# Two of the four complex sums per channel tile moved from GpSimd to VectorE, and GpSimd's splits reordered

### What does this kernel compute?

```python
def bidir_fft_conv(u, h_f, h_b, skip):
    L = u.shape[1]
    filt = jnp.concatenate([h_f, jnp.zeros((1, h_f.shape[1]), jnp.float32),
                            jnp.flip(h_b[1:], axis=0)], axis=0)
    U = jnp.fft.rfft(u.astype(jnp.float32), n=2 * L, axis=1)
    F = jnp.fft.rfft(filt, n=2 * L, axis=0)
    y = jnp.fft.irfft(U * F[None], n=2 * L, axis=1)[:, :L]
    return (y + u.astype(jnp.float32) * skip).astype(u.dtype)

def hyena_mixer(u_raw, conv_fn, conv_w, conv_b, w1, b1, w2, b2, w3, b3, w4, freq, skip):
    u = conv_fn(u_raw, conv_w, conv_b)
    x0, x1, v = jnp.split(u, 3, axis=-1)
    h_f, h_b = hyena_filters(u.shape[1], w1, b1, w2, b2, w3, b3, w4, freq)
    return x0 * bidir_fft_conv(x1 * v, h_f, h_b, skip)
```

### What was edited?

The complex parts of the rounds 2 and 3 (`r >= 2`) are computed by VectorE right behind the round's four products; GpSimd keeps rounds 0 and 1. So GpSimd's split of V's weights follows round 1's parts. GpSimd's `low_taps(ct, 1)` now comes before `fold_taps(ct, 2)`. On VectorE `sum_blocks(ct-1, 0)` moves from behind the products of round 2 to behind `weigh_taps(ct, 0)`.

```diff
             def complex_parts(ct, r):
                 blocks, half = round_of(r)
-                pool.wait_ge(S["prod"], 4 * (ROUNDS * ct + r + 1))
+                rr = ROUNDS * ct + r
+                pool.wait_ge(S["prod"], 4 * (rr + 1))
                 fp, fq = (F[:, 4 * blocks:4 * blocks + 4, 2 * half + n] for n in range(2))
-                add(fq, fq, fp, "pq_done")
-                add(fp, pa, pb, "pq_done", ALU.subtract)
+                pool.tensor_tensor(fq, fq, fp, ALU.add).then_inc(S["pq_done"], 1)
+                pool.wait_ge(S["pq_done"], 2 * rr + 1)
+                pool.tensor_tensor(fp, pa, pb, ALU.subtract).then_inc(S["pq_done"], 1)
...
             split(W_AT[(1, X1)])
+            low_taps(0, 1)
             fold_taps(0, 2)
-            low_taps(0, 1)
             low_taps(0, 2)
             for ct in range(1, KT):
                 split(W_AT[(ct - 1, X0)])
                 complex_parts(ct - 1, 0)
                 complex_parts(ct - 1, 1)
-                complex_parts(ct - 1, 2)
                 split(W_AT[(ct, V)])
-                complex_parts(ct - 1, 3)
                 fold_taps(ct, 0)
                 low_taps(ct, 0)
                 fold_taps(ct, 1)
                 split(W_AT[(ct - 1, ZH)])
+                low_taps(ct, 1)
                 fold_taps(ct, 2)
-                low_taps(ct, 1)
                 low_taps(ct, 2)
...
             complex_parts(KT - 1, 1)
-            complex_parts(KT - 1, 2)
-            complex_parts(KT - 1, 3)
...
                 dve.tensor_tensor(fq, up, fq, ALU.mult).then_inc(S["prod"], 1)
+                if r >= 2:
+                    dve.wait_ge(S["prod"], 4 * rr + 4)
+                    dve.tensor_tensor(fq, fq, fp, ALU.add).then_inc(S["pq_done"], 1)
+                    dve.wait_ge(S["pq_done"], 2 * rr + 1)
+                    dve.tensor_tensor(fp, pa, pb, ALU.subtract).then_inc(S["pq_done"], 1)
...
                 products(ct - 1, 2)
-                sum_blocks(ct - 1, 0)
                 convolve((ct, X1, 3))
                 products(ct - 1, 3)
                 weigh_taps(ct, 0)
+                sum_blocks(ct - 1, 0)
                 convolve((ct - 1, X0, 0))
```

### What did one profiled run look like?

The page is one execution under the profiler, slowest core; times in us unless marked ns, Lnnn a source line. Parts: engine busy times, 40 slices in busy tenths (PEclk is TensorE's granted clock), DMA queues, the critical chain, the costliest instruction groups (busy, mean ns, idle before and its releaser), DMA issues.

```text
span 1186.1 us, 14946 instructions; the slowest of 8 cores (1164.3 to 1186.1 us)
## 1 busy us (share of the span) xinstructions
PE 1100.1 (93%) x5520; PEld 888.8 (75%) x5520; DVE 777.0 (66%) x1304; ACT 439.7 (37%) x798; POOL 330.5 (28%) x209
## 2 busy tenths in 40 slices
PE   5699999999999999999999999899999998999897
PEld 2266888888888888877778778687787777877643
DVE  4597388668765666676775675856657667566554
ACT  4385234343342433434244243333343433424300
POOL 0101100100111101014452542715426345264220
PEclk9699788889999999999989999989899999998999
DMA  9910211112110021010010110200111101016800
GB/s 273 324 61 30 60 36 54 37 41 75 41 31 28 20 75 41 23 36 28 25 51 23 46 40 31 59 23 25 51 41 37 44 25 52 23 34 206 262 0 36
DMA packets 40216, 72.60 MB, mean 61 GB/s; under 512 B 2634, under 2 KB 25356, under 8 KB 38992
## 3 DMA queue, kind: packets, MB, share of 16 engines
q1 hardware_dynamic: 39854, 71.30, 19.6%
q10 hardware_dynamic: 290, 0.34, 0.1%
HBM read 68.75 MB, written 2.89 MB: 60 GB/s over the span
## 4 chain that ended last, share of the span: by engine, by line
PE 59%; DVE 21%; POOL 9%; issue 3%; DMA 3%; ACT 2%; SPq 1%; DVEq 0%; POOLq 0%; ACTq 0%
PE banks L140 36%; POOL buffer L639 8%; DMA buffer<-in_ada_w 3%; PE banks L804 3%; PE banks L832 2%; PE banks L1160 2%; DVE buffer L1592 2%; DVE buffer L1591 2%; DVE buffer L1977 2%; PE banks L1062 2%; PE banks L777 2%; PE banks L823 2%; POOL buffer L621 2%; PE banks L1063 2%; PE banks L1064 2%
## 5 line engine op out<-in xcount | busy, mean ns | idle before, releaser
L140 PE MATMUL banks<-buffer,buffer 128*128 128x512 f32 (+1 forms) x3024 | 676.3, 382 | 19.7 <-POOL buffer L621 19.7
L140 PEld LDWEIGHTS banks<-buffer,buffer 128*128 128x128 f32 x3024 | 545.8, 197 | 121.3 <-POOL buffer L621 21.4
L621 POOL TENSOR_TENSOR buffer<-buffer,buffer 128x1024 fp32r<-128x1024 f32 x52 | 126.3, 2428 | 530.0 <-ACT buffer L1216 528.9
L1591 DVE SCALAR_TENSOR_TENSOR buffer<-banks,buffer,buffer 128x504 f32<-128x504 f32 (+2 forms) x124 | 86.6, 699 | 252.4 <-ACT buffer L1392 139.1
L1392 ACT ACTIVATE buffer<-banks,buffer 128x512 f32<-128x512 f32 (+1 forms) x72 | 54.2, 752 | 239.7 <-PE banks L140 239.7
L639 POOL TENSOR_TENSOR buffer<-buffer 128x384 f32<-128x384 f32 (+1 forms) x80 | 105.7, 1322 | 124.4 <-DVE buffer L1942 83.3
L1279 ACT ACTIVATE buffer<-banks,buffer 128x512 f32<-128x512 f32 (+1 forms) x52 | 37.9, 728 | 209.3 <-PE banks L140 166.5
L639 POOL TENSOR_TENSOR buffer<-buffer,buffer 128x512 f32<-128x512 f32 (+2 forms) x57 | 88.7, 1556 | 70.7 <-ACT buffer L1483 65.7
L1592 DVE SCALAR_TENSOR_TENSOR buffer<-banks,buffer,buffer 128x504 f32<-128x504 f32 (+2 forms) x124 | 86.9, 701 | 4.4
L1062 PE MATMUL banks<-buffer,buffer 128*128 128x384 f32 (+1 forms) x160 | 66.1, 413 | 23.9 <-POOL buffer L639 21.2
L1450 ACT ACTIVATE buffer<-buffer,buffer 128x128 f32<-128x128 f32 x144 | 44.7, 389 | 90.8 <-DVE buffer L1924 90.7
(11 more groups left out here) (188 smaller groups left out, 1303.5 us busy)
## 6 DMA issues: line engine op xcount, KB each, us to landing
buffer<-in_w_in SPq DMA_DIRECT2D x52, 512.0 KB, 3.8
buffer<-in_x_t SPq DMA_DIRECT2D x4, 2048.0 KB, 20.6
buffer<-in_ada_w SPq DMA_DIRECT2D x8, 1024.0 KB, 23.9
buffer<-in_w_out SPq DMA_DIRECT2D x8, 1024.0 KB, 13.4
buffer<-in_filt_w SPq DMA_DIRECT2D x24, 192.0 KB, 2.6
buffer<-in_ada_w SPq DMA_DIRECT2D x8, 512.0 KB, 3.8
buffer<-in_ctx_t SPq DMA_DIRECT2D x1, 1024.0 KB, 36.2
scratch_ys<-buffer SPq DMA_DIRECT2D x8, 128.0 KB, 3.8
```

What stands on the lines that cost most here:

```text
L140: ins = pe.matmul(out, w[:, a, k], x[b][:, k, at:at + width], start=(k == 0 and n == 0), stop=(k == KT - 1 and n == 2))
L621: done(pool.tensor_tensor(weights(n)[:, 1], w_raw, weights(n)[:, 0].bitcast(F32), ALU.subtract), "w_split")
L1591: done(dve.scalar_tensor_tensor(a[:, :, 1:row], b[:, :, 0:row - 1], c[:, 0:1], a[:, :, 1:row], ALU.mult, ALU.add), "tap_mid")
```

### What were the times without the change?

| | |
|---|---|
| time, median of 3 | 1186.24 us (1170.02 to 1256.35) |
| the profiled execution | 1187.84 us, span 1186.1 us |
| TensorE matmuls busy | 1100.1 us (93%) |
| VectorE / ScalarE / GpSimd busy | 777.0 (66%) / 439.7 (37%) / 330.5 us (28%) |
| chain that ended last | PE 59%, DVE 21%, POOL 9% |
| mean granted TensorE clock, cores 0 to 7 | 0.935, 0.937, 0.936, 0.932, 0.943, 0.938, 0.958, 0.964 |
| core spans | 1181.9, 1182.7, 1180.4, 1186.1, 1174.6, 1182.0, 1166.7, 1164.3 us |
| one product of the parts (L1938, DVE, 128x512 from PSUM) | 692 ns |
| one tap of `convolve` (L1591, DVE, 128x504 from PSUM) | 699 ns |
| GpSimd's additions and subtractions (L639, 128x512) | 1556 ns |

### What was expected?

TensorE was taken to bound the Hyena part; 1.5 + 2.9 + 1.2 = 5.6 us per tile, 39 us in seven, less about 5 us for collisions, gave 34 us and 1152 us, with 8 chances in 10 for 1130 to 1174.

### Did it help?

Run time went down by 2.9%.

The changed kernel takes 1149.61 us (median of 4, 1148.48 to 1151.24) against 1184.87 us for the kernel before. The ratio is 0.971, 95% interval 0.966 to 0.976: faster, by 35 us in the medians. On this chip the cores of one die run at a lower clock in some executions, and the ratios and intervals of this document leave those out; where too few executions are left, no interval is given.

The account below looks back on a forecast made before the run.

Parts of the forecast that it names:

- the two terms of the sum: Per channel tile: 1.5 us from V's second projection starting earlier, and 2.9 + 1.2 us from the gap before the third filter group.
- The second gap: TensorE's wait before the third filter group for the taps' low part: goes, 2.9 us per tile plus 1.2 us slow clock.
- ScalarE's earlier rounding: Before the third filter group: ScalarE delivers the low part's rounded source earlier, helping remove the 2.9 us wait.
- The first gap: TensorE's wait before V's first projection for its weights' split: 2.4 us and slow clock stay; V's second projection starts 1.5 us earlier.
- The added sums: VectorE's four new 128x512 sums per tile: 0.7 us each when alone, 1.5 us beside GpSimd.
- The 5 us taken off for collisions: VectorE and GpSimd colliding in SBUF: about 5 us subtracted from the 39 us gain, leaving 34 us.
- The block sums come ahead of X0's convolve: On VectorE, before the convolve freeing the bank for V's second projection: release at about 909.2, where TensorE could go at 906.8.
- The rival of 1209 us: Added sums all beside GpSimd, X0's bank free at 914, TensorE waits 3 us longer per tile; slower by over 2%: 0.06.

### Why was the prediction right?

The forecast was 1152 us, from 5.6 us per channel tile, and the kernel took 1149.6 us, with 5.5 us per tile. The main cause of the gain: in every channel tile TensorE waited 3.0 us before the third filter group for GpSimd's low part of the taps, and ran at half clock for 3.4 or 6.8 us around the end of that wait. Both are gone, and the stretch of the tile that held them fell from 24.6 to 19.0 us. The other wait, 2.35 us before V's first projection, became one of 2.0 us before V's second, and the stretch that holds it stayed at 18.8 and 18.7 us. So the direction and the two places were right, but the two terms of the sum were each off by 1.5 us in opposite ways, and that their sum came out is luck.

- **"The second gap should go, with its slow clock, for 2.9 + 1.2 us": right in kind, too small in size.** The wait for the low part of the taps fell from 21.2 us in seven tiles to nothing. The stretch got shorter by 5.6 us, of which 3.2 are the wait and 2.4 the slow clock. The 1.2 us came from one tile, in which the clock was low for 3.4 us; in four of the six tiles of that core it was low for 6.8 us.
- **The forecast gave that gap to GpSimd's order and to ScalarE's earlier rounding, and this was incomplete.** With only GpSimd's low taps put ahead of the last fold, and all else as before, a tile fell from 77.2 to 72.7 us: the waits of a tile fell by 1.8 us and the missing clock by 3.4 us. But with the low taps back in their old place and the rest of the change kept, the wait came back with only 0.3 to 1.8 us, and a tile took 72.7 us too. There VectorE had weighed the taps 3.9 us ahead of TensorE's need, time enough for GpSimd's fold and low part (2.10 and 1.83 us), against 1.25 us in the kernel before. That comes from the split's new place: with all sums on GpSimd behind it, the lead was 3.7 us as well, as in the changed kernel. Either part takes most of the wait away; both together bring 5.5 us and not 4.5 + 4.5.
- **"The first gap moves more than it goes": right; "it brings 1.5 us": wrong.** The forecast put a gap of 2.4 us, now for the bank that X0's convolve frees, and the trace has 2.0 us for exactly that. V's second projection started 1.6 us earlier, as forecast. But the forecast also said that the slow clock stays, and left it out of the sum: the 24 matmuls behind the new gap took 7.3 us and not 5.7, in all seven tiles, and that took the 1.6 us back. This place brought 0.0 us.
- **"The added sums cost 0.7 us alone and 1.5 us beside GpSimd": right for the first, needlessly cautious for the second.** They took 0.69 us each in all tiles. The 5 us taken off for collisions had no counterpart in them. One of the sums began 0.03 us ahead of the split, and it was the split that took longer, 2.94 us for 2.4.
- **"The block sums come ahead of X0's convolve", counted as a mere cost: this step was wrong.** The place is what keeps the change's gain. VectorE sat idle 2.44 us ahead of that convolve before the change, since ScalarE copies X0 only behind six window functions that follow `weigh_taps`; the block sums now fill that time. Put back to their old place, they ran beside the split, the first of them took 3.43 us instead of 1.22, the idle time of 2.45 us came back, and a tile took 74.5 us or more instead of 71.75. Put behind X0's convolve, they delayed the next taps, and a tile took 73.0 us.
- **VectorE's own sums are what the split's new place needs.** With the split and the low taps in their new places, but all sums on GpSimd, a tile took 75.1 us: VectorE waited 4.63 us for GpSimd's sums, and TensorE 4.4 us for VectorE.
- **The rival of 1209 us** supposed that the added sums all run beside GpSimd and that X0's bank comes free 3 us later. They do not: while the split runs, VectorE is for the most part on operations that read PSUM, the taps of `convolve` and the products, which kept their 0.7 us.

What is left open: why a gap costs clock in one tile and not in the next. Behind a gap of 2.35 us before V's first projection the 24 matmuls took 7.35 us in five tiles of the kernel before and 5.74 us in two; behind 2.0 us after the change they took 7.3 us in all seven; with only the low taps moved, behind 2.36 us, they took 5.73 us in four of seven tiles and 7.3 us in three. The length of the gap alone does not decide it. So of the 5.5 us per tile, the 2.3 us of clock are measured, but no run shows a rule that forecasts them from the gaps.

### What carries over to other kernels?

Where an engine off the critical path releases the busiest one, look at what stands ahead of the releasing instruction in its program order: one line moved ahead of another brought 4.5 us in a tile of 77, more of it in clock than in waiting. Put movable work where its engine waits anyway, and see what the neighbour engine does at that time. Gains of two edits that shorten the same wait do not add, so price them together. When a sum comes out, hold each of its terms against its own stretch of the loop: here one term was 1.5 us too high and the other 1.5 us too low. Read the total from the period of the loop, which after the change agreed between cores within 0.3 us while the spans differed by 28 us.

### What did the runs show of the hardware?

- **VectorE and GpSimd exclude each other for operands in SBUF.** A sum of 128x1024 on VectorE that started 0.6 us behind GpSimd's split took 3.43 us and ended 1.1 us behind the split's end; in the changed kernel, where it begins ahead of GpSimd's folds, it takes 1.22 us. The other way round, the split took 2.94 us where it began beside a sum of VectorE (0.69 us), and 2.4 us otherwise. VectorE's operations that read one operand from PSUM kept their time beside the split (0.69 us for a product). The Trainium skill's page "SBUF — State Buffer", section "SBUF: two separate sides", says that the pair of ports that both engines share is taken for a whole instruction by whoever starts first, and that a VectorE operation with two SBUF inputs needs it; the trace agrees, with 3.43 against 1.22 us.
- **Idle time of TensorE of 2 to 3 us can be paid almost twice.** Behind gaps of 2.0 us in the changed kernel the granted clock was 0.50 for some 3.4 us in all seven tiles, which costs 1.7 us; behind gaps of 2.35 us in five of seven tiles of the kernel before. Around gaps of 2.9 and 3.3 us it was 0.50 for 3.4 or 6.8 us, and behind gaps of 4.4 us for about 6.8 us. But with the low taps alone moved, gaps of 2.36 us cost clock in only three of seven tiles. With gaps of 0.7 us and less the clock rounded to 1.00 over 416 us.
